# New positions for the steps of a prompt tile, and a sample part whose state update is dealt out among its other steps

### What does this kernel compute?

```python
def layer_forward(x, pos, cache_k, cache_v, conv_state, ssm_state, p, decode):
    h = rms_norm(x, p['norm_w'])
    proj = h @ p['w_in']
    q, k, v, z_a, z_s, xbc, dt_raw, g = jnp.split(proj, [...], axis=-1)
    q = partial_rope(rms_norm(q, p['q_norm_w']), pos)
    k = partial_rope(rms_norm(k, p['k_norm_w']), pos)
    o_a = window_attention_decode(...) if decode else window_attention_prompt(q, k, v, p['sinks'])
    o_s, new_conv, new_ssm = ssd_branch(xbc, z_s, dt_raw, conv_state, ssm_state, p, chunk)
    p_a = (o_a * jax.nn.silu(z_a)) @ p['w_attn_proj']
    p_s = o_s @ p['w_ssd_proj']
    merged = jax.nn.sigmoid(g_a) * p_a + jax.nn.sigmoid(g_s) * p_s
    return x + merged @ p['w_out'], new_k, new_v, new_conv, new_ssm

# inside ssd_scan, for a sample sequence (one chunk of 8 tokens, h0 = state_ssm):
h_last = h0 * chunk_decay[..., None, None] + states        # the state update
y_off = einsum('bclgn,bcghpn,bclgh->bclghp', Cs, h0, exp(a_cs))   # C times the old state
```

### What does the change do?

In `tile_turns` every group of steps of a prompt tile gets other fractions. The sample tile gets an order of its own, `sample_turns`: z projections and the first SSD steps, then four rounds, each with one `spre` in two halves, four attention steps, four gates, four sequences of the state update (`sst`, formerly one block) and one group of the SSD, then the tail. For this the sample tile's buffers are other ones: four unit buffers (`Sb`, `hTw[1]`, `mT`, `xin[1]`) in place of three, the spread C matrix in the free half of `xbcT`, the caches in `xn`. Two copies between DRAM tensors (`kws`, `vws`) are issued in prompt tiles 4 and 6 and no longer in the sample tile.

```diff
@@ -117,9 +117,7 @@
         if g == 1 and more:
             turns += [[('xt', t, c + 1, 0)], [('dxe', t, c + 1, 0)]]
         if g == 3:
-            if t == SMP:
-                turns.append([('sstate', t, 0)])
-            elif not more:
+            if t != SMP and not more:
                 turns.append([('sb',) + x])
             if more:
                 turns += [[('xt', t, c + 1, 1)], [('btok', t, c + 1), ('dxe', t, c + 1, 1)]]
@@ -162,39 +160,60 @@
     return turns + [[('wo', t, g, c)] for c in range(chunks(t)) for g in range(2)]
 
 
+def sample_turns():
+
+    t = SMP
+    ssd, gates, attn = ssd_turns(t), gate_turns(t), attn_turns(t)
+    z, qk = z_turns(t), qk_turns(t)
+    turns = [ssd[0], z[0], ssd[1], z[1], ssd[7], z[2], ssd[8], z[3], [('cdall', t, 0)]] + qk[0:2] + z[4:8] + ssd[2:7] + qk[2:] + z[8:12]
+    for g in range(4):
+        sst = [[('sst', t, 4 * g + i)] for i in range(4)]
+        turns += [[('spre', t, g, 0)], sst[0], [('spre', t, g, 1)]]
+        for i in range(4):
+            turns += [attn[4 * g + i], gates[4 * g + i]] + (sst[i:i + 1] if i else [])
+        turns += ssd[9 + 5 * g:14 + 5 * g]
+    return turns + [[('gtanh', t, i)] for i in range(4)] + ssd[29:] + tail_turns(t)
+
+
 def tile_turns(t):
 
-    out = place(xbc_turns(t), t, 0.0, 0.34)
+    out = place(xbc_turns(t), t, 0.032, 0.299)
     if t:
-        out += place([[('yT', t - 1, 1, i)] for i in range(4)], t, 0.03, 0.09)
-        out += place([[('gtanh', t - 1, i)] for i in range(4)], t, 0.01, 0.15)
+        out += place([[('yT', t - 1, 1, i)] for i in range(4)], t, 0.051, 0.162)
+        out += place([[('gtanh', t - 1, i)] for i in range(4)], t, 0.094, 0.172)
         tail = tail_turns(t - 1)
         if t == SMP:
             out += place(tail, t, 0.07, 0.33)
         else:
             z = z_turns(t)
-            out += place(z[0:4] + tail[0:4] + z[4:8] + tail[4:8] + z[8:12], t, 0.04, 0.34)
+            out += place(z[0:4] + tail[0:4] + z[4:8] + tail[4:8] + z[8:12], t, 0.042, 0.34)
             out += place(tail[8:16], t, 0.35, 0.53)
-            out += place(tail[16:], t, 0.56, 0.63)
+            out += place(tail[16:], t, 0.56, 0.612)
     if t == SMP:
-        turns = z_turns(t) + [[('spre', t, g)] for g in range(4)] + qk_turns(t) + attn_turns(t) + ssd_turns(t) + gate_turns(t) + [[('gtanh', t, i)] for i in range(4)] + tail_turns(t)
-        return out + place([[('scin', t, 0)]], t, 0.001, 0.001) + place(turns, t, 0.34, 1.0)
+        return out + place([[('scin', t, 0)]], t, 0.001, 0.001) + place(sample_turns(), t, 0.34, 1.0)
     ssd = ssd_turns(t)
     if t == 0:
         out += place(z_turns(t), t, 0.10, 0.34)
-    out += place(ssd[0:1], t, 0.30, 0.30)
-    out += place(ssd[1:2], t, 0.13, 0.13)
-    out += place(ssd[2:6], t, 0.34, 0.37)
+    out += place(ssd[0:1], t, 0.3, 0.3)
+    out += place(ssd[1:2], t, 0.206, 0.206)
+    out += place(ssd[2:6], t, 0.364, 0.37)
     out += place(ssd[6:7], t, 0.38, 0.38)
-    out += place(ssd[7:9], t, 0.34, 0.38)
-    out += place(ssd[9:], t, 0.39, 1.0)
-    out += place(qk_turns(t), t, 0.34, 0.50)
-    out += place(attn_turns(t), t, 0.50, 0.98)
-    out += place(gate_turns(t), t, 0.62, 0.98)
-    for c in range(chunks(t + 1)):
-        out += place(rms_turns(t + 1)[2 * c:2 * c + 1], t, 0.72 + 0.04 * c, 0.72 + 0.04 * c)
-        out += place(rms_turns(t + 1)[2 * c + 1:2 * c + 2], t, 0.77 + 0.04 * c, 0.77 + 0.04 * c)
-    out += place(vdt_turns(t + 1), t, 0.82 if t + 1 != SMP else 0.92, 0.98)
+    out += place(ssd[7:8], t, 0.279, 0.279)
+    out += place(ssd[8:9], t, 0.388, 0.388)
+    out += place(ssd[9:], t, 0.39, 0.996)
+    out += place(qk_turns(t), t, 0.34, 0.459)
+    out += place(attn_turns(t), t, 0.469, 0.98)
+    out += place(gate_turns(t), t, 0.661, 0.937)
+    rms, vdt = rms_turns(t + 1), vdt_turns(t + 1)
+    for c, p in enumerate((0.74, 0.76)[:chunks(t + 1)]):
+        out += place(rms[2 * c:2 * c + 1], t, p, p)
+    for c, p in enumerate((0.761, 0.799)[:chunks(t + 1)]):
+        out += place(rms[2 * c + 1:2 * c + 2], t, p, p)
+    if t + 1 == SMP:
+        out += place(vdt, t, 0.92, 0.98)
+    else:
+        for turn, p in zip(vdt, (0.814, 0.847, 0.883, 0.91, 0.866, 0.905, 0.916, 1.0, 0.971)):
+            out += place([turn], t, p, p)
     if is_last(t):
         out += place([[('sout', t, 0)]], t, 1.0, 1.0)
...
@@ -407,23 +428,23 @@
         ident = cb[:, C_ID:C_ID + 128]
         ones = cb[:, C_ONES:C_ONES + 128]
         identf = cf[:, F_ID:F_ID + 128]
-        Bm = [P[:, 0:512] for P in Pt]
+        Bm = [P[:, 0:512] for P in Pt[2:4]]
 
         xraw = [P[:].bitcast(F32)[:, 0:NB * (3 + TS)] for P in Pt[0:4]]
         Rr, ogf = [o[:, 0:128] for o in o32], [o[:, 128:192] for o in o32]
         cdall = acc[0][:].rearrange("p (c b) -> p c b", c=16)
-        kcs = [Eb[0][:, 2 * i:2 * i + 2, :] for i in range(2)]
-        vcs = [Eb[1][:, 2 * i:2 * i + 2, :].rearrange("p a b -> p (a b)").rearrange("p (g d) -> p g d", g=4) for i in range(2)]
+        kcs = [xn[:, i * 256:(i + 1) * 256].rearrange("p (r j) -> p r j", r=2) for i in range(2)]
+        vcs = [xn[:, 512 + i * 256:768 + i * 256].rearrange("p (g d) -> p g d", g=4) for i in range(2)]
         hists = S[:, 0:24 * NB * 3].rearrange("p (c x) -> p c x", c=24)
         yoffs = S
         h0b = [zs[:, 1, i * 512:(i + 1) * 512].rearrange("p (c m) -> p c m", c=4) for i in range(4)]
         h0b += [ynT[:, 4 * i:4 * i + 4, 128:256] for i in range(4)]
 
         H8, RM = (R[1][:].rearrange("p h l -> p (h l)")[:, i:j] for i, j in ((0, 512), (512, 576)))
-        CM = [gT[:].rearrange("p a b -> p (a b)")[:, i * 2048:(i + 1) * 2048].rearrange("p (b l) -> p b l", b=NB) for i in range(2)]
-        units = [gT[:].rearrange("p a b -> p (a b)")[:, 0:2048], gT[:].rearrange("p a b -> p (a b)")[:, 2048:4096],
-                 qT[:].rearrange("p a b -> p (a b)")[:, 0:2048]]
-        unit = [u.bitcast(F32).rearrange("p (c n) -> p c n", c=8) for u in units]
+        CM = xbcT[:, 0:16, 128:256]
+        CMd = xbcT[:].rearrange("p a b -> p (a b)")
+        units = [Sb[:], hTw[1][:].rearrange("p a b -> p (a b)")[:, 0:2048], mT[:].rearrange("p a b -> p (a b)")]
+        unit = [u.bitcast(F32).rearrange("p (c n) -> p c n", c=8) for u in units] + [xin[1][:].rearrange("p (c n) -> p c n", c=8)]
 
         steps = all_steps()
...
-                    pe.wait_ge(s_cm, 2 * g + 3)
-                    open_bank(u, b)
-                    for bb in range(NB):
+                    _, _, g, part = s
+                    bk, b, u = bank(s[0:3])
+                    if part == 0:
+                        pe.wait_ge(s_cm, 2 * g + 3)
+                        open_bank(u, b)
+                    for bb in range(8 * part, 8 * part + 8):
                         x = g * NB + bb
                         pe.wait_ge(ld_h0[x % 8], 16 * (x // 8 + 1))
-                        i = T.matmul(bk[:, 0:512], lhsT=CM[g % 2][:, bb, :], rhs=h0b[x % 8], start=(bb == 0), stop=(bb == NB - 1))
+                        i = T.matmul(bk[:, 0:512], lhsT=CM[:, bb, :], rhs=h0b[x % 8], start=(bb == 0), stop=(bb == NB - 1))
                         i.then_inc(s_h0 if bb < NB - 1 else full[b], 1)
                 elif k == 'asmp':
...
+                    dve.wait_ge(free[tb], fcount[tb, tu])
+                    if bb >= 2:
+                        _, pb, pu = bank(('sst', bb - 2, 3))
+                        dve.wait_ge(full[pb], pu)
+                    V.tensor_scalar(out=Bm[bb % 2][:], in0=Btok[0][:], scalar1=cf[:, F_SEL + bb:F_SEL + bb + 1], scalar2=None, op0=ALU.mult).then_inc(s_bm, 1)
+                    for q4 in range(4):
+                        ui = (bb * 2 + q4 // 2) % 4
+                        uu = (bb * 2 + q4 // 2) // 4 + 1
+                        c0 = q4 * 4
+                        bk, b, u = bank(('sst', bb, q4))
+                        hv = unit[ui][:, (q4 % 2) * 4:(q4 % 2) * 4 + 4, :]
+                        x = (bb * 4 + q4) * 2
+                        dve.wait_ge(ld_u[ui], 16 * uu)
+                        V.tensor_tensor(out=hv, in0=hv, in1=cdall[:, c0:c0 + 4, bb:bb + 1].to_broadcast([128, 4, 128]), op=ALU.mult).then_inc(s_h, 1)
+                        dve.wait_ge(full[b], u)
+                        dve.wait_ge(s_h, x + 1)
+                        V.tensor_tensor(out=hv, in0=hv, in1=bk[:, 0:512].rearrange("p (c n) -> p c n", c=4), op=ALU.add).then_inc(s_h, 1)
...
@@ -1595,23 +1619,24 @@
                         G.memset(S[:], 0.0).then_inc(s_Sz, 1)
                         G.memset(Sb[:], 0.0).then_inc(s_Sz, 1)
                 elif k == 'spre':
-                    g = s[2]
-                    if g == 0:
-                        _, b, u = bank(('ps', t - 1, 7))
-                        pool.wait_ge(full[b], u)
-                        pool.wait_ge(free[b], fcount[b, u])
-                        pool.wait_ge(s_y, 3 * (n_g(t - 1, 1, 3) + 1))
-                        G.memset(gT[:], 0.0).then_inc(s_cm, 1)
-                        pool.wait_ge(s_cm, 1)
```

(118 more changed lines are left out.)

4 lines of the change are left out of this document (removed).

### Where does the old version spend its time?

How to read it: one execution, slowest core, us unless ns; L and a number is a source line. 1 busy time by engine, 2 the same in 40 slices (tenths; PEclk the granted TensorE clock), 3 DMA queues, 4 the chain that set the end, 5 groups by cost and what they waited for, 6 DMA issues and landing times.

```text
span 3137.1 us, 64080 instructions; the slowest of 8 cores (3105.3 to 3137.1 us)
## 1 busy us (share of the span) xinstructions
PE 2413.9 (77%) x19730; PEld 1616.0 (52%) x19730; DVE 2096.7 (67%) x4601; ACT 1503.2 (48%) x3529; POOL 325.2 (10%) x587
## 2 busy tenths in 40 slices
PE   3467889898989888989898888989898986554114
PEld 2235556666665656556566565656565664313113
DVE  4257677877787877767778787877778684103543
ACT  2145455656565655555656565655565554203000
POOL 1001011010100000011000000101010100252000
PEclk9789999999999999989999999999999997855556
DMA  7777876564646554646465655655564553893466
GB/s 151 162 172 218 205 245 242 177 233 180 234 171 238 180 211 160 234 143 233 177 232 175 226 187 211 208 195 196 202 216 162 192 196 129 262 155 60 128 173 215
DMA packets 192159, 602.92 MB, mean 192 GB/s; under 512 B 36836, under 2 KB 113636, under 8 KB 131720
## 3 DMA queue, kind: packets, MB, share of 16 engines
q0 software_dynamic: 95840, 502.91, 50.3%
q1 hardware_dynamic: 95992, 95.94, 9.5%
HBM read 572.32 MB, written 70.39 MB: 205 GB/s over the span
## 4 chain that ended last, share of the span: by engine, by line
PE 37%; DVE 21%; DMA 20%; issue 13%; ACT 7%; DVEq 1%; SPq 1%; POOL 1%; ACTq 0%; POOLq 0%
PE bank L580 15%; DMA wbf<-wbuf 8%; PE bank L672 6%; DMA sss<-gT 4%; PE bank L663 3%; PE bank L834 2%; DMA ynT<-sssmT 2%; DVE yt L1437 2%; PE bank L645 2%; PE bank L844 2%; DVE yt L1432 2%; DMA sss<-qT 2%; DMA wbuf<-wbf 2%; DVE o L1374 2%; DVE S L1454 1%
## 5 line engine op out<-in xcount | busy, mean ns | idle before, releaser
L580 PE MATMUL bank<-hT,wbuf 128*128 128x259 bf16 (+2 forms) x5504 | 733.9, 281 | 61.7 <-DMA wbuf<-wbf 15.5
L1353 DVE SCALAR_TENSOR_TENSOR acc<-bank,prm_sb,acc 128x256 f32<-128x256 f32 x1152 | 550.1, 482 | 269.3 <-ACT acc L1014 187.7
L580 PEld LDWEIGHTS bank<-hT,wbuf 128*128 128x128 bf16 x5504 | 527.9, 101 | 223.2 <-issue 97.2
L1571 POOL DMA_DIRECT2D wbuf<-wbf x416 | 220.7, 531 | 2422.3 <-PE bank L580 1279.0
L672 PE MATMUL bank<-wbuf,hT 128*128 128x512 bf16 x1056 | 255.0, 386 | 23.5 <-DMA wbuf<-wall 16.2
L1014 ACT ACTIVATE acc<-bank,prm_sb 128x256 f32<-128x256 f32 x384 | 180.1, 472 | 179.1 <-PE bank L580 179.0
L834 PE MATMUL bank<-ynT,wbuf 128*128 128x256 bf16 (+1 forms) x2176 | 254.5, 271 | 10.1 <-DMA wbuf<-wbf 6.4
L834 PEld LDWEIGHTS bank<-ynT,wbuf 128*128 128x128 bf16 x2176 | 203.7, 98 | 46.7 <-issue 14.6
L1030 ACT ACTIVATE xbcT<-acc,prm_sb 128x256 bf16<-128x256 f32 (+1 forms) x408 | 199.6, 493 | 26.0 <-DVE acc L1353 26.0
L1125 ACT ACTIVATE gT<-bank 128x256 bf16<-128x256 f32 (+1 forms) x272 | 101.9, 378 | 220.8 <-DMA sss<-gT 195.4
L1093 ACT ACTIVATE Eb<-bank 128x512 bf16<-128x512 f32 x264 | 151.1, 601 | 78.9 <-PE bank L769 75.5
(11 more groups left out here) (226 smaller groups left out, 4582.0 us busy)
## 6 DMA issues: line engine op xcount, KB each, us to landing
wbuf<-wbf POOLq DMA_DIRECT2D x416, 1024.0 KB, 7.1
xin<-xp SPq DMA_DIRECT2D x64, 512.0 KB, 6.8
wbuf<-wall POOLq DMA_DIRECT2D x26, 1024.0 KB, 9.8
wbf<-wbuf POOLq DMA_DIRECT2D x26, 1024.0 KB, 11.4
yp<-sttr SPq DMA_DIRECT2D x64, 256.0 KB
gT<-sssm SPq DMA_DIRECT2D x22, 512.0 KB, 4.8
sss<-gT SPq DMA_DIRECT2D x22, 512.0 KB, 5.6
qT<-sssm SPq DMA_DIRECT2D x10, 512.0 KB, 4.8
```

What stands on the lines that cost most here:

```text
L580: i = T.matmul(bk[:, 0:n], lhsT=wbuf[ws][:, kc, cj * 128:(cj + 1) * 128], rhs=src[:, kc, 0:n], start=(kc == 0), stop=(kc == 7))
L1353: V.scalar_tensor_tensor(out=a, in0=src, scalar=w, in1=a, op0=ALU.mult, op1=ALU.add).then_inc(s_taps, 1)
L1571: G.dma_start(out=wbuf[w][:], in_=wbf[g] if t else wall[g]).then_inc(ld_w[w], 16)
```

### How fast was the old version?

| what | us |
|---|---|
| time, median of 3 runs | 3362.3 |
| the three runs | 3147.86, 3362.3, 3370.86 |
| the profiled execution's own time | 3139.27 |
| span of the profiled core (core 3, the slowest) | 3137.1 |
| spans of the 8 cores | 3105.3 to 3137.1 |
| TensorE busy, of the span | 2413.9 (77%) |
| VectorE busy, of the span | 2096.7 (67%) |
| ScalarE busy, of the span | 1503.2 (48%) |

### What was expected?

It took the sample tile's chain of 32 stores, about 198 us, as the floor of the dealt stage, and the prompt's TensorE as nearly full. 3139 - 112 - 10 = 3017 us; it stated 3025 us, range 2960 to 3240 us.

### Did it help?

New time over old: 0.9226, so faster.

| what | before | after |
|---|---|---|
| times, us | 3146.18 to 3370.86 (4 runs) | 2897.0 to 2911.33 (4 runs), median 2899.39 |
| ratio, 95% interval | | 0.9226 (0.9202 to 0.9249) |
| span of the slowest core, us | 3137.1 | 2909.2 |
| TensorE busy | 2413.9 (77%) | 2341.0 (80%) |
| VectorE busy | 2096.7 (67%) | 2078.8 (71%) |

Before's times spread by 7% because some of its runs were disturbed; the ratio leaves those out and stands against about 3140 us. The kernel is 7.7% faster, some 243 us. The trace of after holds only 19460 of the kernel's 19730 matmuls, though all of its weight loads, so TensorE's busy time of after is somewhat too low.

What follows compares the result with a forecast made beforehand.

Steps and rivals of the forecast that it cites:

- The prompt was forecast at 10 us: Prompt tiles: TensorE busy 144.34 of 160 us, new positions can win only some of the remaining 16; 10 us gained, an estimate.
- The sample tile was forecast at 112 us: Sample tile, stages from 2716 to 3103 us: 387 us become perhaps 275, 112 us less.
- a chain of stores of 198 us: Sample tile's dealt state update: one store in flight, 32 units at 6.2 us, about 198 us as floor, other work beneath.
- 77 us around it: Sample tile: about 77 us for the first projections and for state loads sharing the DMA engines with stores.
- the other side: Whole kernel ends at 3160 us: attention and state update add up, DMA engines limit, prompt positions cost TensorE 3 us a tile.

### Why the direction was right and the size half of what came

**The main cause.** The kernel went from about 3140 to 2899 us. More than half of that, 134 us, came from the new positions of the steps in the prompt tiles, through which TensorE waits less for VectorE and ScalarE: with them alone the kernel took 0.9574 of its time, and TensorE's idle time in three tiles fell from 49.5 to 29.3 us. With the new sample part alone it took 0.9639, 113 us less, and the two multiply to 0.9228 against 0.9226 for the whole change.

**The prompt was forecast at 10 us and gave 134.** This is the term that failed. The forecast read that TensorE was busy 144 of 160 us and took the other 16 us as little to win and as easily lost. But 16 us in 160 are much over a whole prompt: three prompt tiles of 455 us held 49.5 us of idle TensorE, some 260 us in sixteen tiles. The list of TensorE's waits in those three tiles names it nearly whole, and seven entries make 37.5 us of it: the transposed key waiting for ScalarE (8.7 us), attention and the SSD waiting for a ScalarE step of the gates (7.4 and 3.8), the SSD waiting for the query's normalization on VectorE (5.7 and 3.5), the step that prepares the decays waiting for its operand `alo` (4.8), and the SSD waiting for its operand `Eb` (3.6). With the new positions alone the same 3380 matmuls took 429 us with 29.3 us idle. Of the 26 us won, 20.2 were idle time and 5.8 busy time; sixteen tiles at this rate give 139 us, and 134 were measured.

What one such wait is, the trace of before shows instruction by instruction (engine, line, duration, and in brackets the idle time before and its end):

```profile
1753.29 1.89 PE L645 MATMUL bank<-wbuf,hT 128*128 128x512 bf16 x8
...
1758.06 1.89 PE L645 MATMUL bank<-wbuf,hT 128*128 128x512 bf16 x8
...
1760.05 0.60 ACT L981 ACTIVATE sqq<-bank 128x512 bf16<-128x512 f32 x1 [1.13 <-PE bank L645]
...
1760.75 0.69 DVE L1265 TENSOR_REDUCE qss<-sqq 128x8 f32<-128x512 bf16 x1 [2.69 <-ACT sqq L981]
1761.58 0.22 ACT L987 ACTIVATE qrs<-qss 128x16 f32<-128x16 f32 x1 [0.94 <-DVE qss L1265]
...
1762.75 0.28 DVE L1281 TENSOR_TENSOR qr<-bank,qrs 128x128 f32<-128x128 f32 x1
...
1763.18 0.22 PE L784 MATMUL bank<-Dhi,xbcT 128*128 128x128 bf16 x1 [1.05 <-DVE qr L1281]
```

The two halves of a q projection (L645) leave their results in two PSUM banks. The normalization takes both halves together and passes from ScalarE to VectorE, back and to VectorE again, so the first half's bank, written by about 1755 us, comes free only when the step that writes `qr` ends at 1763.03. The SSD's matmul at L784 does not use q at all. The kernel hands its eight banks out in turn, and by its list of steps this SSD step is the eighth user after the first half of q, so it gets that bank, and TensorE stands still for it. In the new list the same SSD step gets the bank of another step, and the wait for `qr` at this line is gone. Moving a step thus changes which pairs are too close, also of steps that have no data in common. Of the 37.5 us, the waits for the gates and for the query's normalization, 20.4 us, are for a bank in this way; those for the key, `alo` and `Eb`, 17.1 us, are for the step's own operand. Neither kind of these waits is left with the new positions, but for 1.9 us on the query's normalization. The Trainium skill, in "Perfetto Trace Analysis", section "Matmuls", says that independent matmul groups should rotate through different PSUM banks, so that the evacuation of one overlaps the next one's matmuls. This trace agrees: TensorE worked on in the other banks while this one was held from about 1755 to 1763 us. It adds the price of a slow evacuation in such a rotation, 1.05 us of idle TensorE here.

**No single move explains it.** With the next tile's norm, key/value and dt steps put back alone, the kernel took 2986.41 us, 87 more; with convolution, tail, q and attention put back alone 2976.31 us, 77 more; with all put back 127 more. Each mixture brought waits of its own, in each 8.6 us in three tiles at one line. With the gates alone put back it took 2907.78 us, 8 more by the medians and 13 by the ratios, with overlapping intervals, although 11.2 us of the waits in three tiles of before had been named after the gates' line.

**The sample tile was forecast at 112 us and gave 113, in part by luck.** The forecast had the stages from the start of the products with the old state to the last unit of the state update go from 387 to 275 us, as a chain of stores of 198 us and 77 us around it. In the trace of after that stretch is 286 us (2594.84 to 2881), 101 less than before. The chain is 250 us of it, with only 36 around it: 52 us too little and 41 us too much in the forecast, which nearly cancel. That the kernel keeps one store in flight at a time was read rightly; that the stores would keep their old pace was not. They took 7.8 us a unit, where they had taken 5.8 before (185 us for 32 units; the forecast's own 6.2 was already above that). DMA lines of before, then of after, for the stretch behind the prompt (count, size, median us from issue to landing):

```profile
gT<-sssm SPq DMA_DIRECT2D x22, 512.0 KB, 4.8
sss<-gT SPq DMA_DIRECT2D x22, 512.0 KB, 5.6
...
ynT<-sssmT POOLq DMA_DIRECT2D x32, 128.0 KB, 6.0
```

```profile
Sb<-sssm SPq DMA_DIRECT2D x8, 512.0 KB, 7.1
...
ynT<-sssmT POOLq DMA_DIRECT2D x32, 128.0 KB, 10.4
...
sss<-hT SPq DMA_DIRECT2D x8, 512.0 KB, 8.0
...
sss<-xin SPq DMA_DIRECT2D x8, 512.0 KB, 6.0
```

Loads and stores that used to run in stages of their own now share the DMA engines. The Trainium skill says in "DMA: Bandwidth & Descriptors", section "Issuing engines are not separate DMA queues", that transfers started by different engines run on the same 16 DMA engines and interleave. The trace agrees: into the two buffers of the transposed state, GpSimd's loads went from 5.9 and 6.0 to 7.8 and 10.4 us, and the stores of SyncE's queue from 5.6 to between 6.0 and 8.0, by buffer. With the state update in one block the stores are back at 5.4 to 5.6 us, so it is the dealing that slows them. Overlap gave back about 65 us of what it hid: the chain of stores was 185 us long alone and 250 us dealt out.

With the state update set back in one block behind the four rounds the kernel took 2949.91 us, so the dealing is worth 50 us. With the window copies also back in the sample tile it took 2967.62 us, so their move is worth some 13 to 18 us, with overlapping intervals. Some 45 to 50 us remain. The traces put most of it ahead of the block, where state products, attention and SSD took 202 us before and 155 to 158 with the new order; the block itself is 11 us shorter (185 to 174) and what follows it 10. That the loads of the old state now run beneath attention fits it, but no run took that order alone, so it is argued and not shown.

**The range and the other side.** The sum of the forecast, 3139 less 112 and 10, is 3017 us, and the 8 us up to the stated 3025 have no term. Both were too high, and the measured 2899.39 us lies under the lower end of 2960 us: room had been left above, for the spread of before's runs, and too little below, as the prompt term was given no room to be large. The side that would have ended slower, at 3160 us, named three effects without a sum. The DMA engines did grow busier (a share of 0.78 to 0.89 while the update was dealt out, 0.58 before while it ran alone), but inside the gain. Attention's round trips and the state update overlapped: 286 us together, where with the update in one block behind the rest they took 332. And the prompt, for which it had TensorE lose 3 us a tile, gained 8 to 9 a tile.

### What carries over to other kernels?

Before calling a 90% busy engine full, list its waits in one steady tile and multiply by the tiles: waits of up to 2.5 us, each once or twice a tile, made most of 49.5 idle us in three tiles here, and another order of the steps took 20 of them. Compare the counts of matmuls and weight loads first: where matmul records are missing, a busy share is too low. Where banks or buffers rotate, look for waits between steps that share no data, and judge whole schedules, since with either end of the new one put back most of its gain was gone (87 and 77 of 127 us). When stages that use the same DMA engines are overlapped, price the transfers at a slower pace than they had alone, here 7.8 us a unit in place of 5.8.

### What did the runs show of the hardware that I had not expected?

The same 3380 matmuls were busy 405.5 us before and 399.7 us with the new positions, both at a granted clock of 0.98. Busy time does not simply follow idle time: with the next tile's steps put back it was 408.2 us at a clock of 0.97, with 40.8 us idle. The ends of matmuls are modelled in the profile, so the 5.8 us can be a matter of the record; that three tiles together took 26 us less is not. In the sample tile the granted clock stays near its lower level of 1.2 GHz (0.57 of 2.4 GHz over the last 431 us of before, 0.59 over the last 325 us of after), though TensorE's busy share there rose from 34% to 40%.
